# A hybrid mixer layer on eight cores: two sets of TensorE transposes handed to transposing DMAs

**Trace summary.** One profiled execution on the slowest core, in us unless ns is written; L12 is line 12 of the kernel. 1 busy time (PEld: TensorE's weight loads), 2 busy tenths in 40 slices (PEclk: granted clock), 3 DMA queues, 4 the chain that ended last, 5 costly groups with the idle time before them and its releaser, 6 DMA issues.

```text
span 2626.2 us, 50874 instructions; the slowest of 8 cores (2618.2 to 2626.2 us)
## 1 busy us (share of the span) xinstructions
PE 2385.0 (91%) x14486; PEld 1177.1 (45%) x14486; DVE 1874.2 (71%) x3832; ACT 1527.8 (58%) x3289; POOL 1130.1 (43%) x1542
## 2 busy tenths in 40 slices
PE   1888879999999999999999994799999999999997
PEld 1334434444544544454545553344444444444443
DVE  3566647777777777777777774588787878778785
ACT  1666646666666676666666664365564646465462
POOL 2122044444443444344434442355554554645554
PEclk9898889999999999999999996899999999999999
DMA  9897222334421222110000025321112010211101
GB/s 177 161 157 142 64 88 40 58 59 77 77 47 28 50 49 43 32 41 33 32 18 34 33 73 171 105 81 65 65 41 73 33 73 28 79 34 64 49 33 49
DMA packets 75538, 174.38 MB, mean 66 GB/s; under 512 B 7465, under 2 KB 44841, under 8 KB 74578
## 3 DMA queue, kind: packets, MB, share of 16 engines
q1 hardware_dynamic: 48274, 128.10, 14.4%
q0 software_dynamic: 26992, 43.03, 12.7%
HBM read 180.03 MB, written 51.40 MB: 88 GB/s over the span
## 4 chain that ended last, share of the span: by engine, by line
PE 63%; DVE 14%; ACT 9%; issue 9%; DMA 2%; POOL 2%; DVEq 1%; ACTq 0%; another core or an unknown queue 0%; POOLq 0%; SPq 0%
PE bank L997 21%; PE bank L803 14%; PE bank L1009 12%; ACT P L1030 2%; DVE mrow L1557 2%; DVE bank L1552 2%; DMA w_ga<-w_ada 2%; DVE ya L1633 2%; ACT sq L1030 2%; PE bank L744 2%; ACT L1030 2%; PE bank L726 1%; PE bank L906 1%; PE bank L824 1%; DVE stats L1418 1%
## 5 line engine op out<-in xcount | busy, mean ns | idle before, releaser
L997 PE MATMUL bank<-h2T,w_up 128*128 128x512 bf16 x2816 | 613.5, 380 | 19.8 <-DVE acc L1749 13.9
L997 PEld LDWEIGHTS bank<-h2T,w_up 128*128 128x128 bf16 x2816 | 275.3, 98 | 356.1 <-issue 28.1
L1009 PE MATMUL bank<-w_down_sb,fbuf 128*128 128x512 bf16 x1408 | 307.6, 379 | 0.1
L1030 ACT ACTIVATE acc<-bank,cb,cw 128x512 f32<-128x512 f32 x352 | 272.9, 781 | 35.7 <-POOL fbuf L1966 34.0
L1746 DVE SCALAR_TENSOR_TENSOR acc<-bank,cw,acc 128x511 f32<-128x511 f32 x352 | 261.5, 743 | 43.9 <-ACT acc L1030 36.7
L1749 DVE SCALAR_TENSOR_TENSOR acc<-bank,cw,acc 128x510 f32<-128x510 f32 x352 | 263.4, 748 | 37.0 <-DVE acc L1746 0.5
L1826 POOL TENSOR_TENSOR rn<-mv,small 128x1 f32<-128x1 f32 x162 | 40.1, 247 | 525.2 <-DVE mv L1423 524.3
L1966 POOL TENSOR_TENSOR fbuf<-acc,acc 128x512 bf16<-128x512 f32 x176 | 223.9, 1272 | 31.0 <-ACT acc L1030 26.3
L1009 PEld LDWEIGHTS bank<-w_down_sb,fbuf 128*128 128x128 bf16 x1408 | 136.9, 98 | 161.4 <-issue 0.6
L1030 ACT ACTIVATE halo<-bank 128x2 f32<-128x2 f32 x352 | 60.4, 172 | 221.7 <-PE bank L997 160.6
L1552 DVE COPY_PREDICATED bank<-cst,bank 128x256 f32<-128x256 int32 x264 | 110.9, 420 | 109.8 <-PE bank L906 109.7
(11 more groups left out here) (251 smaller groups left out, 4796.5 us busy)
## 6 DMA issues: line engine op xcount, KB each, us to landing
xr<-x_main SPq DMA_DIRECT2D x33, 512.0 KB, 5.3
s_x<-xr SPq DMA_DIRECT2D x33, 512.0 KB, 3.8
xa<-s_x SPq DMA_DIRECT2D x33, 512.0 KB, 3.5
xb<-s_x SPq DMA_DIRECT2D x32, 512.0 KB, 3.4
out<-xb SPq DMA_DIRECT2D x32, 512.0 KB, 2.6
xr<-x_pre SPq DMA_DIRECT2D x31, 512.0 KB, 8.2
s_up<-w_up POOLq DMA_DIRECT2D x8, 1408.0 KB, 17.7
w_up<-s_up SPq DMA_DIRECT2D x11, 1024.0 KB, 9.7
```

Of the source, the lines that this page charges most:

```text
L997: m = te.matmul(bk[:, :], lhsT=w_up[c // 4][:, kc, (c % 4) * 128:(c % 4 + 1) * 128], rhs=h2T[:, kc, :], start=(kc == 0), stop=(kc == KC - 1))
L1009: m = te.matmul(bk[:, :], lhsT=fbuf[:, kk, s * 128:(s + 1) * 128], rhs=w_down[:, kk, half * 512:(half + 1) * 512], start=(kk == 0), stop=( ...
L1030: ac.activation(out=out, in_=in_, func=func, **kw).then_inc(s.sem, s.up(*event))
```

**Old kernel.**

| | us |
|---|---|
| time before, median of 3 (lowest, highest) | 2634.57 (2630.47, 2637.1) |
| profiled execution, its own time | 2627.74 |
| span of its slowest core | 2626.2 |
| TensorE busy, matmuls | 2385.0 (91%) |
| VectorE busy | 1874.2 (71%) |
| ScalarE busy | 1527.8 (58%) |
| GpSimd busy | 1130.1 (43%) |

**Reference program.**

```python
h    = LN(x) * (1 + scale1) + shift1
proj = h @ w_in                     # linear attention q,k,v,r, low-rank gate | sliding attention q,k,v | branch gates
y_A  = rms_norm(gla_chunked(qa, ka, va, log_a)) * silu(ra)    # gated linear attention, 4 heads
y_B  = swa_with_sinks(rope(qb), rope(kb), vb, sinks)          # sliding-window attention, 16 heads, window 128
y    = sigmoid(g_a) * y_A + sigmoid(g_b) * y_B
x    = LN_1(alpha * x + gate1 * (y @ w_o))
h2   = LN(x) * (1 + scale2) + shift2
u    = causal_conv3(h2 @ w_up)
x    = LN_2(alpha * x + gate2 * ((gelu(u_gate) * u_val) @ w_down))
```

**Patch.** qtm, and qm and km as one tile qk, are transposed into qT and kqT by two DMAs per block that SyncE issues; kqT's halves change places. TensorE's and ScalarE's units for them go. y's transposes move to the end of TensorE's step and from bank 4 to bank 6, `wo` comes after `A`, and ScalarE's copy to yT waits for the DMA that reads qtm.

```diff
-PE_STEP = [("kqT", "t", 0), ("lra", "s", 0), ("sc", "t", 0), ("wo", "w", 0), ("kv", "s", 0), ("A", "t", 0), ("wo", "w", 1), ("U", "t", 0), ("sc", "t", 1),
+PE_STEP = [("lra", "s", 0), ("sc", "t", 0), ("kv", "s", 0), ("A", "t", 0), ("wo", "w", 0), ("wo", "w", 1), ("U", "t", 0), ("sc", "t", 1),
...
-           ("ga", "s", 0), ("ga", "s", 1), ("xT", "n", 0), ("gb", "s", 0), ("y", "t", 0), ("gb", "s", 1)]
+           ("ga", "s", 0), ("ga", "s", 1), ("xT", "n", 0), ("gb", "s", 0), ("gb", "s", 1), ("y", "t", 0)]
...
+            def turn_q(s):
+                sy.wait_ge(g_qtm.sem, g_qtm.of(s))
+                sy.wait_ge(a_qtm.sem, a_qtm.of(s, 1))
+                if s:
+                    sy.wait_ge(p_mix.sem, p_mix.of("sc", s - 1, 3))
+                sy.dma_start_transpose(out=qT[:, :, :], in_=qtm[:, :, :].rearrange("p a d -> p (a d)")).then_inc(d_qT.sem, d_qT.landed(s))
+            def turn_qk(t):
+                sy.wait_ge(v_km.sem, v_km.of(t))
+                if t:
+                    sy.wait_ge(p_mix.sem, p_mix.of("o", t - 1, 1))
+                sy.dma_start_transpose(out=kqT[:, :, :], in_=qk[:, :, :].rearrange("p a b -> p (a b)")).then_inc(d_kq.sem, d_kq.landed(t))
...
-            for s in range(2, NSUB):
+            for s in range(NSUB):
                 if s == LAST:
                     sy.wait_ge(d_cast_up.sem, d_cast_up.of(7))
                     load_up(0, 3)
-                store_x1(s - 2)
-                if s + 2 < NSUB:
+                if s >= 2:
+                    store_x1(s - 2)
+                turn_q(s)
+                turn_qk(s)
+                if s >= 2 and s + 2 < NSUB:
                     load_x(s + 2)
...
-            def kqT_(t, a):
-                bkb = take(6, ("kqT", t), a_kqT, t)[:, :].bitcast(BF16)
-                te.wait_ge(v_km.sem, v_km.of(t))
-                for i in range(8):
-                    src = (km if i < 4 else qm)[:, (i % 4) * 128:(i % 4 + 1) * 128]
-                    m = te.transpose(bkb[:, i * 128:(i + 1) * 128], src, ident_bf[:, :])
-                done(m, p_mix, "kqT", t)
...
             def A_(t, a):
                 bk = take(7, ("A", t), v_AT, t)
-                te.wait_ge(a_kqT.sem, a_kqT.of(t))
+                te.wait_ge(d_kq.sem, d_kq.of(t))
...
             def sc(t, u):
...
-                    te.wait_ge(a_qT.sem, a_qT.of(t))
+                    te.wait_ge(d_qT.sem, d_qT.of(t))
...
             def swaT(s, a):
-                if s >= 0:
-                    bkb = take(6, ("qT", s), a_qT, s)[:, :].bitcast(BF16)
-                    te.wait_ge(g_qtm.sem, g_qtm.of(s))
-                    te.wait_ge(a_qtm.sem, a_qtm.of(s, 1))
-                    for c in range(8):
-                        m = te.transpose(bkb[:, c * 128:(c + 1) * 128], qtm[:, 2 * c:2 * c + 2, :].rearrange("p a d -> p (a d)"), ident_bf[:, :])
-                    done(m, p_mix, "qT", s)
...
             def y(t, a):
-                bkb = take(4, ("y", t), a_yT, t)[:, :].bitcast(BF16)
+                bkb = take(6, ("y", t), a_yT, t)[:, :].bitcast(BF16)
...
@@ ScalarE @@
-            def kqT_(t, a):
-                bkb = full(p_mix, ("kqT", t), "kqT", t)[:, :].bitcast(BF16).rearrange("p (i t) -> p i t", i=8)
-                if t:
-                    after(p_mix, "o", t - 1, 1)
-                act(kqT[:, :, :], bkb, AF.Copy, a_kqT, t)
...
             def swaT(s, a):
-                if s >= 0:
-                    bkb = full(p_mix, ("qT", s), "qT", s)[:, :].bitcast(BF16).rearrange("p (c t) -> p c t", c=8)
-                    if s:
-                        after(p_mix, "sc", s - 1, 3)
-                    act(qT[:, :, :], bkb, AF.Copy, a_qT, s)
...
             def y(t, a):
                 bkb = full(p_mix, ("y", t), "y", t)[:, :].bitcast(BF16).rearrange("p (k t) -> p k t", k=KC)
+                if t + 1 < NSUB:
+                    after(d_qT, t + 1)
                 act(yT[:, :, :], bkb, AF.Copy, a_yT, t)
```

More of the change, by code:

```diff
@@ L124, in mix_steps @@
     return out
-PE_STEP = [("kqT", "t", 0), ("lra", "s", 0), ("sc", "t", 0), ("wo", "w", 0), ("kv", "s", 0), ("A", "t", 0), ("wo", "w", 1), ("U", "t", 0), ("sc", "t", 1),
+PE_STEP = [("lra", "s", 0), ("sc", "t", 0), ("kv", "s", 0), ("A", "t", 0), ("wo", "w", 0), ("wo", "w", 1), ("U", "t", 0), ("sc", "t", 1),
            ("v", "s", 0), ("z", "s", 0), ("v", "s", 1), ("sc", "t", 2), ("o", "t", 0), ("qb", "s", 0), ("qb", "s", 1), ("pt", "t", 0), ("D", "s", 0),
            ("sc", "t", 3), ("q", "s", 0), ("k", "s", 0), ("pv", "t", 0), ("r", "s", 0), ("pt", "t", 1), ("r", "s", 1), ("pv", "t", 1), ("swaT", "s", 0),
[1 row of a table removed]
-ACT_STEP = [("kqT", "t", 0), ("lra", "s", 0), ("sc", "t", 0), ("kv", "s", 0), ("v", "s", 0), ("sc", "t", 1), ("z", "s", 0), ("v", "s", 1), ("ln1", "w", 0),
[1 row of a table added]
+ACT_STEP = [("lra", "s", 0), ("sc", "t", 0), ("kv", "s", 0), ("v", "s", 0), ("sc", "t", 1), ("z", "s", 0), ("v", "s", 1), ("ln1", "w", 0),
             ("sc", "t", 2), ("qb", "s", 0), ("qb", "s", 1), ("o", "t", 0), ("D", "s", 0), ("ln", "n", 0), ("sc", "t", 3), ("r", "s", 0), ("r", "s", 1),
-            ("swaT", "s", 0), ("ga", "s", 0), ("ga", "s", 1), ("xT", "n", 0), ("gb", "s", 0), ("y", "t", 0), ("gb", "s", 1)]
-DVE_STEP = [("sc", "t", 0), ("wo", "w", 0), ("A", "t", 0), ("wo", "w", 1), ("kv", "s", 0), ("sc", "t", 1), ("U", "t", 0), ("ln1", "w", 0), ("sc", "t", 2),
+            ("swaT", "s", 0), ("ga", "s", 0), ("ga", "s", 1), ("xT", "n", 0), ("gb", "s", 0), ("gb", "s", 1), ("y", "t", 0)]
+DVE_STEP = [("sc", "t", 0), ("A", "t", 0), ("wo", "w", 0), ("wo", "w", 1), ("kv", "s", 0), ("sc", "t", 1), ("U", "t", 0), ("ln1", "w", 0), ("sc", "t", 2),
             ("z", "s", 0), ("ln", "n", 0), ("qb", "s", 0), ("pt", "t", 0), ("qb", "s", 1), ("D", "s", 0), ("o", "t", 0), ("sc", "t", 3), ("q", "s", 0),
@@ L160 @@
 LAST, PREV = NSUB - 1, NSUB - 2
-PE_TURN = [("kqT", LAST, 0), ("sc", LAST, 0), ("wo", PREV, 0), ("A", LAST, 0), ("wo", PREV, 1), ("sc", LAST, 1), ("fxT", -1, 0), ("sc", LAST, 2), ("o", LAST, 0), ("fhalo", 0, 0),
+PE_TURN = [("sc", LAST, 0), ("wo", PREV, 0), ("A", LAST, 0), ("wo", PREV, 1), ("sc", LAST, 1), ("fxT", -1, 0), ("sc", LAST, 2), ("o", LAST, 0), ("fhalo", 0, 0),
            ("fxT", 0, 0), ("pt", LAST, 0), ("fhalo", 0, 1), ("sc", LAST, 3), ("fxT", 0, 1), ("pv", LAST, 0), ("fxT", 0, 2), ("fhalo", 0, 2), ("pt", LAST, 1),
            ("fxT", 0, 3), ("pv", LAST, 1), ("fup", 0, 0), ("fup", 0, 1), ("y", LAST, 0), ("fup", 0, 2), ("wo", LAST, 0), ("wo", LAST, 1), ("fup", 0, 3), ("fup", 0, 4)]
-ACT_TURN = [("kqT", LAST, 0), ("sc", LAST, 0), ("fln", -1, 0), ("sc", LAST, 1), ("ln1", PREV, 0), ("fln", 0, 0), ("sc", LAST, 2), ("fxT", -1, 0), ("o", LAST, 0),
+ACT_TURN = [("sc", LAST, 0), ("fln", -1, 0), ("sc", LAST, 1), ("ln1", PREV, 0), ("fln", 0, 0), ("sc", LAST, 2), ("fxT", -1, 0), ("o", LAST, 0),
             ("fxT", 0, 0), ("sc", LAST, 3), ("fln", 0, 1), ("fln", 0, 2), ("fxT", 0, 2), ("fln", 0, 3), ("fup", 0, 0), ("fup", 0, 1), ("y", LAST, 0),
@@ L321, in build @@
         U = r2.put("U", [128, 4, 256])
-        qm = r2.put("qm", [128, 512], BF16)
-        km = r2.put("km", [128, 512], BF16)
+        qk = r2.put("qk", [128, 2, 512], BF16)
+        qm, km = qk[:, 0, :], qk[:, 1, :]
         fbuf_at = r2.at
@@ L447, in build @@
                                     "cast_up", "cast_down"))
+        d_kq, d_qT = sig("d_kq"), sig("d_qT")
         d_rowb = [sig("d_rowb%d" % i) for i in range(2)]
@@ L460, in build @@
         p_pre, p_mix, p_ffn = sig("p_pre"), sig("p_mix"), sig("p_ffn")
[L462 to L465, removed]
+        a_silc, a_trig, a_xn, a_hTp, a_lraP, a_z, a_w, a_kTM, a_GT, a_U, a_hT, a_lra, a_v, a_kv, a_qtm, a_P, a_es, a_E, a_e, a_sq, \
+            a_rms, a_kT, a_sil, a_RA, a_SB, a_yT, a_h2T, a_halo, a_acc, a_gelu, a_norm = (
+            sig("a_" + n) for n in ("silc", "trig", "xn", "hTp", "lraP", "z", "w", "kTM", "GT", "U", "hT", "lra", "v", "kv", "qtm", "P",
+                "es", "E", "e", "sq", "rms", "kT", "sil", "RA", "SB", "yT", "h2T", "halo", "acc", "gelu", "norm"))
         v_c, v_sc, v_ang, v_row, v_one, v_stat, v_hTp, v_ls, v_scan, v_tot, v_kout, v_s0, v_G, v_Gb, v_GT, v_hT, v_ropek, v_ropeq, v_cp, v_m, v_AT, v_U, \
@@ L861, in D_ @@
                 done(m, p_mix, "D", s, 1)
-            def kqT_(t, a):
-                bkb = take(6, ("kqT", t), a_kqT, t)[:, :].bitcast(BF16)
-                te.wait_ge(v_km.sem, v_km.of(t))
-                for i in range(8):
-                    src = (km if i < 4 else qm)[:, (i % 4) * 128:(i % 4 + 1) * 128]
-                    m = te.transpose(bkb[:, i * 128:(i + 1) * 128], src, ident_bf[:, :])
-                done(m, p_mix, "kqT", t)
             def A_(t, a):
                 bk = take(7, ("A", t), v_AT, t)
-                te.wait_ge(a_kqT.sem, a_kqT.of(t))
+                te.wait_ge(d_kq.sem, d_kq.of(t))
                 for h in range(4):
-                    m = te.matmul(bk[:, h * 128:(h + 1) * 128], lhsT=kqT[:, h, :], rhs=kqT[:, 4 + h, :], start=True, stop=True)
```

(11 more changed lines are left out.)

**Outcome.** Change in run time: -0.55%.

| | before | after |
|---|---|---|
| time, median of 13 runs each | 2634.59 us | 2618.26 us |
| ratio, 95% interval | | 0.9945 [0.9928, 0.9963] |
| profiled execution, its own time | 2627.74 us | 2615.52 us |

What follows compares the result with a forecast made beforehand. TensorE was taken to bound the mixers. Removing 1.2 us of transposes a step over 33 steps makes 39 us; less a quarter, about 30 us gained, hence 2605 us, between 2588 and 2650.

Steps and rivals of the forecast that it cites:

- a quarter that it gave back: Off the 39 us gain: a quarter for weight loads and hand-offs the transposes hid and the FFN turn, leaving about 30 us.
- TensorE bounds the mixers, and 1.2 us of transposes a step leave it: Mixers: TensorE busy 96.41 of 100 us; 16 transposes fewer, 0.43 and 0.75 us, save 1.2 us a step, 39 over 33.
- The copy to yT: End of step: y's transposes no longer precede a projection; their evacuation is covered by lra, scores, kv and A; no size.
- The DMAs land in time: Each step: two 256 KB transposing DMAs have 12 to 14 us; at twice a plain transfer's 3.5 us both arrive.
- The turn is within the quarter: Turn to FFN: last transposes stand on SP's queue behind loads of w_up; cost included in the quarter given back.
- The strongest way to slower: Every step: transposing DMAs take about 10 us, TensorE waits 4 us, 33 times: about 2730 us; chance of slower 0.18.

**Why the prediction was right in its direction and about twice too large.**

The forecast was 30 us faster; the change gained about 15. The main cause of what was measured: the 28 steps in the middle of the mixers gain 25.2 us, 0.9 us each as forecast, but the two ends lose 7.4 us (the first four steps) and 3.9 us (the turn to the FFN). The forecast had counted the first steps like any others, and the turn as part of a quarter that it gave back and that the steps alone used up. What costs at the start is SyncE's list, which it works in order: with the first block's two transposing DMAs issued sooner and nothing else changed, the first four steps took 11.6 us less. At the turn that list is shown to have taken 2.0 us. With the first block's two issued sooner and the last block's transpose of qk later, the kernel took 2602.15 us, 29 us less than the kernel before beside it.

- *TensorE bounds the mixers, and 1.2 us of transposes a step leave it.* The size came out, in part by luck. TensorE's busy time fell by 32.2 us in the 28 steps, 1.15 us each. But with the DMAs alone, and y's transposes and wo left in the old order, it fell by 0.89 us a step; the rest came with the new order, which the sum did not count. The matmuls with w_o and w_gb, which the old order splits with other units between the halves, take 202.6 us in the 28 steps on core 3 after and 211.9 with the DMAs alone. The 1.2 us had been read from the starts of weight loads, which run beside earlier matmuls. From matmul to matmul it is 0.45 and 0.54 us, 0.99 in all, in the timeline of the kernel before:

```profile
1014.29 0.61 PE L938 MATMUL bank<-ident_bf,qtm 128*128 128x128 bf16 x8
1014.74 0.22 PE L942 MATMUL bank<-ident_bf,ktm 128*128 128x128 bf16 x1
...
1022.78 0.39 PE L868 MATMUL bank<-ident_bf,km 128*128 128x128 bf16 x4
...
1023.32 0.61 PE L815 MATMUL bank<-hT,w_sm 128*16 128x128 bf16 x8
```

- *A quarter of it is given back, for weight loads, hand-offs and the turn.* Right in size for a step: 37.6 to 36.7 us. But it is waits that grew, from 33.6 to 42.8 us in the 28 steps, with a new one of 0.6 us a step for lraT (the low-rank gate's tile), whose copy on ScalarE now stands behind yT's; the wait for the probabilities P at U (a product of linear attention), 0.35 us a step, went.
- *The copy to yT, with y's transposes at the end, is covered by the units lra, scores, kv and A.* For yT, yes; but it pushed the copy of lraT back, and kv, a projection, waits for the bank that this copy empties. It cost little: with y's transposes moved behind lra, the wait for lraT vanished, that for P at U returned (8.5 us in 24 steps), TensorE's busy time rose, and the 28 steps gained 0.7 us.
- *The DMAs land in time, since the operands are ready 12 to 14 us early.* **This is the step that failed.** It was read from one step in the middle of the mixers and multiplied by 33. In the middle it holds: the DMAs landed in 5.9 and 3.2 us (medians), against a guess of up to 7. In the first step, on core 6, the operand was ready at 365.5 us and its DMA issued at 378.65, behind loads of w_o on the same queue, and TensorE waited 14.65 us. With the two issues moved up and the same traffic, the first four steps took 159.5 us, 4.2 less than in the kernel before, where they had taken 7.4 more.
- *The turn is within the quarter.* It was named, but the quarter was used up by the steps, and what is shown of its cost came the other way round: not the transpose stood behind the loads of w_up, the loads of w_up and xa stood behind the transpose. The turn lost 3.9 us; moving that transpose behind the loads gave 2.0 of them back, and the rest stays open.
- *The strongest way to slower, DMAs of 10 us each and a wait in every step,* did not come: from 500 to 1500 us the core shown waited once for qT, 0.7 us.

What the prediction did not ask is whether both halves of the change are needed. With the DMAs alone the ratio was 1.0 [0.9976, 1.0024]: the 28 steps gained 11.2 us, y's transposes waited 0.5 us a step for GpSimd's ybf, their operand, and the two ends took the rest. With the new order alone the 28 steps took 10.5 us more and the kernel 2642 to 2646 us, beside 2631 before. Together the 28 steps gain 25.2: the new order is worth 14.0 us beside the DMAs, and costs 10.5 without them. TensorE's busy time falls with it either way (7.2 and 7.6 us); the waits decide.

**What to carry to other kernels.**

When work moves from a busy engine to a DMA, look up every place in the issuing engine's list where the issue lands, above all the first and the last step: what it waits behind, and what then waits behind it. A slack read from a step in the middle says nothing of these. And when two edits come together, neither one's effect alone need show in the time; cut the span into parts, since a total of zero can be a gain in the steps and a loss at the ends.

**What the runs showed of the hardware.**

A transposing DMA costs its issuer more than a plain one. Two steps of SyncE's timeline after, core 6, the second later in the mixers:

```profile
599.09 0.33 SPq L571 DMA_DIRECT2D s_x<-xr  x1
601.96 1.85 SPq L614 DMA_TRANSPOSE qT<-qtm  x1
604.50 9.29 SPq L621 DMA_TRANSPOSE kqT<-qk  x1
...
823.50 4.72 SPq L614 DMA_TRANSPOSE qT<-qtm  x1
828.37 1.23 SPq L621 DMA_TRANSPOSE kqT<-qk  x1
```

A plain store of 512 KB takes SyncE 0.33 us, the issue of a transpose of 256 KB 1.23 us at least; from 457 to 715 us, where the DMA share is highest (0.54 from 600 to 700), the one for kqT takes 6.9 to 9.3 us, from 750 to 1117 us the one for qT takes 4.1 to 5.2, and from 1153 us on nearly all are at 1.23 to 1.3. What holds an issue up was not tried. It cost little here: the fifth step is 36.6 us long, the last ones 36.5. Landing took 3.0 to 14.5 us.

The transposing DMAs move small packets: on the pages the packets of under 512 B went from 7465 to 77161, which is 1056 more for each of the 66 DMAs of 256 KB.
